# Every fourth expert row of the third token block added by VectorE

## The diff under test

The last argument of `Gather` is the block from which on VectorE adds every fourth V row; it goes from 3 to 2.

```diff
@@ stage_first @@
-        g = Gather(K, c1, list(range(TB)), x, 0.0, 2.6, (6, 7), 9, 4, 3)
+        g = Gather(K, c1, list(range(TB)), x, 0.0, 2.6, (6, 7), 9, 4, 2)
```

## The computation

```python
def expert_block(args):
    hb, eb, gb = args
    a = jax.nn.gelu(jnp.einsum('td,ted->te', hb, u_tab[eb]).astype(jnp.float32), approximate=False)
    w = (gb * a).astype(hb.dtype)
    return jnp.einsum('te,ted->td', w, v_tab[eb])
```

```python
mix = jnp.concatenate([y_diff..., y_sb...], axis=-1)
h = h + jnp.einsum('bse,ed->bsd', mix, w_out[l])
u2 = rms_norm_2(h, norm2_w[l])
gate = jnp.einsum('bsd,df->bsf', u2, w_gate[l])
up = jnp.einsum('bsd,df->bsf', u2, w_up[l])
h = h + jnp.einsum('bsf,fd->bsd', jax.nn.silu(gate) * up, w_down[l])
```

## The kernel as it stood

| | |
|---|---|
| time, median of 3 runs | 2362.72 us (2362.11 to 2369.01) |
| profiled execution, own time | 2364.64 us |
| its span | 2362.8 us |
| TensorE busy | 2127.9 us (90%) |
| VectorE busy | 1506.8 us (64%) |
| ScalarE busy | 993.9 us (42%) |
| GpSimd busy | 939.2 us (40%) |
| mean granted TensorE clock | 0.974 |
| moved by transfers | 726.76 MB, mean 308 GB/s |

### One profiled run, no edit

One profiled execution on the slowest core, in us unless ns is written; L12 is line 12 of the kernel. 1 busy time (PEld: TensorE's weight loads), 2 busy tenths in 40 slices (PEclk: granted clock), 3 DMA queues, 4 the chain that ended last, 5 costly groups with the idle time before them and its releaser, 6 DMA issues. The chain is left out here.

```text
span 2362.8 us, 24970 instructions
## 1 busy us (share of the span) xinstructions
PE 2127.9 (90%) x8631; PEld 1393.9 (59%) x8631; DVE 1506.8 (64%) x2989; ACT 993.9 (42%) x2306; POOL 939.2 (40%) x696
## 2 busy tenths in 40 slices
PE   7998888999999777786999998898999989898999
PEld 4787676555555323332666444565666667777887
DVE  5758456789895677755677975676777763472111
ACT  3215534434333222232543578445334345465443
POOL 3532003343434433443333433333344306235887
PEclk9998899999999999999999999999999999999999
DMA  7730045999999999999999999999999963103554
GB/s 272 265 116 1 1 189 215 394 419 410 420 405 394 420 419 421 420 419 420 388 395 367 416 417 333 396 393 381 420 419 420 419 258 146 72 1 118 180 184 160
DMA packets 111082, 726.76 MB, mean 308 GB/s; under 512 B 12520, under 2 KB 13547, under 8 KB 29803
## 3 DMA queue, kind: packets, MB, share of 16 engines
q0 software_dynamic: 74800, 540.59, 56.1%
q1 hardware_dynamic: 35520, 184.43, 20.7%
q10 hardware_dynamic: 634, 0.14, 0.0%
HBM read 716.45 MB, written 8.66 MB: 307 GB/s over the span
## 5 line engine op out<-in xcount | busy, mean ns | idle before, releaser
L1386 PE MATMUL ps<-uv_ring_a,expert_diag_a 128*128 128x512 f32 x1920 | 891.0, 609 | 129.1 <-ACT expert_diag_a L1362 110.6
L1151 POOL DMA_INDIRECT uv_ring_a<-in_peer_uv_dram,expert_idx x512 | 587.0, 1146 | 930.2 <-PE ps L1386 895.8
L1303 DVE CUSTOM_DVE_ANT_0 uv_ring_a<-uv_ring_a,x_rows 128x1024 f32<-128x1024 f32 x512 | 620.5, 1220 | 156.8 <-DMA uv_ring_a<-in_peer_uv_dram,expert_idx 156.0
L1386 PEld LDWEIGHTS ps<-uv_ring_a,expert_diag_a 128*128 128x128 f32 x1920 | 359.3, 193 | 568.7 <-issue 356.8
L1347 ACT ACTIVATE expert_gelu_a<-expert_dot_a 128x2 f32<-128x2 f32 x256 | 52.1, 204 | 766.0 <-DVE expert_dot_a L1303 765.8
L1476 DVE TENSOR_TENSOR w_low_a<-w_raw,w_high_a 128x1024 fp32r<-128x1024 f32 x142 | 173.5, 1223 | 186.9 <-ACT w_high_a L1468 186.3
L1476 POOL TENSOR_TENSOR w_low_b<-w_raw,w_high_b 128x1024 fp32r<-128x1024 f32 x96 | 229.3, 2392 | 157.6 <-ACT w_high_b L1468 104.5
L1468 ACT CAST w_high_a<-w_raw 128x1024 fp32r<-128x1024 f32 x146 | 151.0, 1038 | 90.2 <-PE ps L1489 71.0
L1362 ACT ACTIVATE expert_diag_a<-ident,expert_weight_a 128x128 f32<-128x128 f32 x480 | 169.2, 395 | 6.4 <-PE ps L1386 5.9
L1468 ACT CAST w_high_b<-w_raw 128x1024 fp32r<-128x1024 f32 x98 | 102.8, 1052 | 110.0 <-PE ps L1489 78.0
L1353 ACT ACTIVATE expert_weight_a<-expert_gelu_a,expert_gate 128x1 f32<-128x1 f32 x512 | 123.0, 287 | 8.9
(11 more groups left out here) (475 smaller groups left out, 3483.3 us busy)
## 6 DMA issues: line engine op xcount, KB each, us to landing
w_raw<-in_w_gu_dram SPq DMA_DIRECT2D x44, 1024.0 KB, 7.5
w_raw<-in_w_in_dram SPq DMA_DIRECT2D x24, 1024.0 KB, 5.8
w_raw<-in_w_down_dram SPq DMA_DIRECT2D x22, 1024.0 KB, 6.9
w_raw<-in_w_out_dram SPq DMA_DIRECT2D x16, 1024.0 KB, 7.7
w_raw<-in_w_peer_q_dram SPq DMA_DIRECT2D x16, 1024.0 KB, 9.4
in_raw<-in_w_in_dram SPq DMA_DIRECT2D x20, 512.0 KB, 6.8
uv_ring_a<-in_peer_uv_dram,expert_idx POOLq DMA_INDIRECT x512, 13.9
swab<-in_w_ada_dram SPq DMA_DIRECT2D x13, 512.0 KB, 6.6
```

Source lines behind the costliest of these rows:

```text
L1151: pool.indirect_dma_start(out=self.ring[:, n % self.RING, :], out_offset=None, in_=K.uv, in_offset=bass.IndirectOffsetOnAxis(ap=K.idx[self ...
L1303: dve.tensor_tensor_reduce(u, u, self.h[b][:, :], 1.0, 0.0, ALU.mult, ALU.add, self.a[:, s:s + 1]).then_inc(self.s_dot, 1)
L1386: ins = nc.tensor.matmul(self.bank(half), self.diag[q % self.DIAGS][:, :], self.ring[:, n % self.RING, D + 512 * half:D + 512 * half + 512 ...
```

## Forecast, written ahead of the run

No single engine was taken to bound the third token block; its gather waits for buffers released by TensorE's expert matmuls. A gain of 16 us less 4 on VectorE saves 12 us: 2351 us, range 2336 to 2373.

## Timing with the edit

The kernel now needs 0.61% more time.

| | before | after |
|---|---|---|
| time, median of 17 runs each | 2362.99 us | 2377.16 us |
| ratio, with its 95% interval | | 1.0061 (1.0052 to 1.0070) |
| profiled execution, span | 2362.8 us | 2375.3 us |
| mean granted TensorE clock | 0.974 | 0.962 |
| TensorE, VectorE busy | 2127.9, 1506.8 us | 2097.3, 1544.7 us |

The account below looks back on a forecast made before the run.

Parts of the forecast that it names:

- The prices on VectorE and ScalarE: Third token block: VectorE gains 32 row additions of 1,281 ns, 41 us; ScalarE loses 32 diagonals of 395 ns, 13 us.
- TensorE's: Third token block: the change takes 32 pairs of matmuls from TensorE, 32 x 2 x 609 ns = 39 us.
- VectorE's room: Third token block: VectorE has room on average, but not from 1,300 to 1,400 us, losing some 3 to 5 us.
- the release of the buffers: Third token block: the gather waits for TensorE's expert matmuls to release ring buffers; faster release gives at most 30 us.
- The expected gain: Third token block: 8 of 10 us back from 1,200 to 1,300 us, 8 of 20 in two other short stretches.
- The prediction's rival: VectorE's queue, full while routing the last block, delays dots and splits; TensorE's clock falls; 2373 us; chance of slower 0.24.
- Where the last block begins later, the end follows: After the third token block: the last block starts 12 us earlier and the kernel's end follows.

## Afterwards

### Why the prediction was wrong

The forecast was 2351 us, 12 us faster; measured were 2377.16 us, 14 us slower than 2362.99, and outside the range. The main cause is VectorE's additional time in the block's first 88 slots, beside the routing of the last block: the additions delay the dots from which the rest of the gather follows. The kernel before with nothing but 32 such operations added on VectorE took 2376.22 us against 2364.0 (ratio 1.0045, 1.0024 to 1.0067); the changed kernel with its additions cut to 8 columns, the rest of these rows left out, took 2357.93 us (ratio 0.9974, 0.9955 to 0.9993); with additions in the first 88 slots only it took 2381.47 us against 2364.84 (ratio 1.0077, 1.0053 to 1.0101).

- **The prices on VectorE and ScalarE were right, TensorE's was too low.** An addition on VectorE took 1,278 ns (forecast 1,281), a diagonal on ScalarE 395 ns. For TensorE the sum took 32 x 2 x 609 ns = 39 us, as if 609 ns were a matmul; it is one of two overlapping records of a matmul, and a row takes 1.71 us in the timeline, about 55 us for 32. More relief than forecast, and a slower kernel all the same.
- **The step that failed is VectorE's room.** The prediction took VectorE's busy share of each 100 us as its room. It charged nothing in three stretches and 3 to 5 us in the one that would go over 100%. The load alone cost 10.6 us by the ratio. By the trace 6.7 us were already lost after the block's first 32 slots. There VectorE's work grew from 85.2 to 92.8 us, it still stood idle for 34 us, and the stretch grew from 120.0 to 126.7 us. An idle microsecond counts as room only if the queue could spend it on work that stands further back. Of the 41 us that VectorE was idle from 1,120 to 1,405 us, 24.8 went to waits for the high part of the next weight, which ScalarE makes and VectorE needs for the low part. In the next 24 slots the queue could use it: 7.0 us more work, and nothing lost. In the trace VectorE works off its queue in order. The dot of slot 281, at 1209.37 us, started behind an addition that it did not need, 3.73 us after the dot before it, where the kernel before took 2.54. At 16 of the 22 dots right behind one of the early additions the distance grew by 1.1 to 1.3 us; with the additions cut to 8 columns it grew by 0.3 us at most. The Trainium skill, page "TensorE: Matmul & The Clock Gate", section "Architectural detail: the array is 16× 32×32, not 1× 128×128", says the same of VectorE and ScalarE: a strict first-in, first-out queue. The trace agrees, with these delays.
- **So the release of the buffers was read one step too short.** The prediction read from the buffers' release that relief of TensorE would speed up the gather. GpSimd did wait 258 us for TensorE's expert matmuls, but these wait for diagonals, the diagonals for weights, and the weights for VectorE's dots. Waits from 1,120 to 1,405 us (who, for whom: us, times, longest), in the kernel before and then in the changed one:

```profile
POOL uv_ring_a L1151 <- PE ps L1386: 181.2, 86, 9.8
ACT expert_gelu_a L1347 <- DVE expert_dot_a L1303: 89.0, 35, 7.4
...
PE ps L1386 <- ACT expert_diag_a L1362: 10.4, 12, 2.0
```

```profile
POOL uv_ring_a L1151 <- PE ps L1386: 165.9, 61, 8.8
ACT expert_gelu_a L1347 <- DVE expert_dot_a L1303: 112.8, 38, 7.4
...
PE ps L1386 <- ACT expert_diag_a L1362: 34.1, 21, 5.5
...
POOL uv_ring_a L1151 <- DVE expert_sum_a L1257: 10.2, 4, 4.5
...
POOL uv_ring_a L1151 <- DVE expert_sum_a L1254: 5.1, 1, 5.1
```

  Work was taken from the later engines of this chain, ScalarE and TensorE, and given to the first. ScalarE waits 24 us longer for dots, TensorE 24 us longer for diagonals; part of this is time that the relief had freed and that ends in waiting. GpSimd now also waits 15.3 us for buffers that VectorE's additions release. The loss does not need these waits, since VectorE loaded alone releases no buffer; what they add to it was not tried.
- **The expected gain was there, but only without the load.** With the additions cut short the gather won 7.7 us over the block (forecast 16 before VectorE's price), and the kernel 0.26%. The two effects do not add: 10.6 us of load less 6.1 us of relief would be some 4 us slower, and 14 were measured. With the full load on VectorE the relief gave nothing back: 2377.16 us with it, 2376.22 us with the load alone, on two occasions that agree on the kernel before within about 1 us. That TensorE then only waits longer for late dots fits the trace; how much of the rest the lower clock and the buffers released by VectorE took stays open.
- **The prediction's rival named the right engine, and half of its mechanism.** It said that VectorE's queue would delay dots and splits, and that the clock would fall, with 2373 us. The clock did fall: the time at the lower level from 1,110 to 1,540 us rose from 27.3 to 88.7 us. But with zero matmuls in TensorE's place, clock at 0.95 to 0.97, the changed kernel still took 2377.4 us; and the kernel with short additions, 64.9 us at the lower level, was faster than the one before. That most of the low clock fell into time in which TensorE would have waited is read from these two runs and not shown by itself. In one profile each, the dot of slot 384 comes 4.7 us sooner with the zero matmuls, so the low clock could be up to 4.7 of the 14.0 us; the timed runs show no price for it. With 32 rows less and longer waits TensorE is 77 to 86% busy here and more often at the lower level. The busy share alone does not tell the clock: in the kernel before, from 900 to 1,000 us, TensorE is 76% busy at a granted clock of 0.97, and after the change, from 1,300 to 1,400 us, 77% busy at 0.88. The row of the kernel before (us; busy us of TensorE, weight loads, VectorE, ScalarE, GpSimd; granted clock, DMA share, GB/s):

```profile
900.00:1000.00 100.00, 76.30 (x176) 31.69 (x176) 67.49 (x187) 25.68 (x100) 39.90 (x39) 0.97 1.01 420
```

  The Trainium skill, page "TensorE: Matmul & The Clock Gate", section "What's actually happening", describes this clock as held low by default and released by activity. The trace agrees in the direction.
- **Where the last block begins later, the end follows.** This step of the prediction held: the loss at slot 384 (the last block's first) was 14.0 us in the trace, at slot 511 13.6.

What stays open is the block's late part. With additions only in its last 40 slots the changed kernel took 2367.11 us against 2364.84 (ratio 1.0020, 1.0006 to 1.0034), although the gather was 4.0 us ahead for a while.

### What to carry to other kernels

Before moving work to an engine with idle time, find where that engine stands in the chain that frees the buffers. At its head, with a queue worked off in order, a busy share does not tell the room: here 7.5 us more work cost 6.7 us in a stretch where VectorE was 71% busy, and nothing in one where it was 81% busy. Look at what stands right behind the added work, and at what the idle time waits for. To price such a move, load the receiving engine alone with an operation of the same length whose result nobody uses, and in a second run shorten the moved operation in place; the two tell the load from the relief. A clock that falls beside a loss is not shown to be its cause until the loss goes away with the clock put back.

### What the runs showed of the hardware

- In the changed kernel the time at TensorE's lower clock level was put back from 88.7 to 41.0 us with zero matmuls, and the kernel's time stayed (2377.16 and 2377.4 us): here, where TensorE waited for others, the clock level did not set the time.
- A similar busy share of TensorE went with different clocks: 76% with a granted clock of 0.97 in one stretch of the kernel before, 77% with 0.88 in one of the changed kernel.
- An addition of 8 columns with two tensor inputs still takes 216 ns of VectorE where 1,024 columns take 1,278. That is 1.05 ns for each further column, and by an estimate from these two some 208 of the 216 ns are a fixed part.
